# Moving half of a depthwise convolution behind the first attention turns, and a silu by Ln and Exp

**Profiler page.** How to read it: one execution, slowest core, us unless ns; L and a number is a source line. 1 busy time by engine, 2 the same in 40 slices (tenths; PEclk the granted TensorE clock), 3 DMA queues, 4 the chain that set the end, 5 groups by cost and what they waited for, 6 DMA issues and landing times.

```text
span 2082.0 us, 21098 instructions
## 1 busy us (share of the span) xinstructions
PE 1865.3 (90%) x8704; PEld 867.0 (42%) x8704; DVE 479.8 (23%) x945; ACT 195.8 (9%) x390; POOL 15.0 (1%) x30
## 2 busy tenths in 40 slices
PE   7998999999987959999988989989889889889897
PEld 4545445444444435443442433433433424334332
DVE  2453345224338240101101101101101011011011
ACT  2130014101135110000000000000000000000000
POOL 0000000100000000000000000000000000000000
PEclk9899799999997977999999999999999999999999
DMA  6102020134110615999999999999999999999998
GB/s 237 45 0 81 0 81 1 41 109 119 61 41 1 278 56 218 425 425 425 425 425 425 426 426 426 425 425 426 425 426 426 426 424 425 426 425 426 426 425 348
DMA packets 82037, 598.54 MB, mean 287 GB/s; under 512 B 8825, under 2 KB 18169, under 8 KB 32713
## 3 DMA queue, kind: packets, MB, share of 16 engines
q1 hardware_dynamic: 81992, 597.93, 69.6%
HBM read 591.38 MB, written 2.10 MB: 285 GB/s over the span
## 4 chain that ended last, share of the span: by engine, by line
PE 66%; DMA 25%; DVE 5%; ACT 2%; issue 1%; SPq 0%; DVEq 0%; ACTq 0%
DMA arena<-in_w 25%; PE PS L1208 21%; PE PS L1676 14%; PE PS L1645 11%; PE PS L1633 6%; PE PS L1688 3%; PE PS L1508 1%; PE PS L1665 1%; PE PS L1331 1%; PE PS L1391 1%; DVE arena L785 1%; PE PS L1261 1%; PE PS L1421 1%; PE PS L1405 1%; DVE arena L1180 1%
## 5 line engine op out<-in xcount | busy, mean ns | idle before, releaser
L1645 PE MATMUL PS<-arena 128*64 128x512 f32 (+1 forms) x3072 | 636.3, 563 | 90.2 <-DMA arena<-in_w 90.2
L1208 PE MATMUL PS<-arena 128*128 128x512 f32 (+6 forms) x1168 | 447.9, 543 | 3.9 <-DVE arena L996 1.4
L1645 PEld LDWEIGHTS PS<-arena 128*64 128x64 f32 x3072 | 210.8, 137 | 517.8 <-issue 365.5
L1676 PE MATMUL PS<-arena 128*64 128x512 f32 x1408 | 308.6, 596 | 20.3 <-ACT arena L696 19.7
L1208 PEld LDWEIGHTS PS<-arena 128*128 128x128 f32 (+1 forms) x1168 | 210.3, 194 | 226.0 <-issue 216.1
L1676 PEld LDWEIGHTS PS<-arena 128*64 128x64 f32 x1408 | 120.5, 138 | 197.3 <-issue 172.0
L1169 DVE TENSOR_TENSOR arena<-arena,PS 128x1408 f32<-128x1408 f32 x16 | 25.9, 1622 | 706.0 <-PE PS L1645 706.0
L1633 PEld LDWEIGHTS PS<-arena 128*128 128x128 f32 x1024 | 122.1, 201 | 10.3 <-issue 10.3
L1633 PE MATMUL PS<-arena 128*128 128x64 f32 x1024 | 124.3, 285 | 1.2 <-DVE arena L1158 1.2
L694 ACT ACTIVATE arena<-PS 128x1408 f32<-128x1408 f32 x16 | 21.5, 1344 | 731.2 <-PE PS L1645 731.2
L1688 PE MATMUL PS<-arena 64*128 64x512 f32 x256 | 77.1, 629 | 12.6 <-DVE arena L1180 12.6
(11 more groups left out here) (242 smaller groups left out, 906.3 us busy)
## 6 DMA issues: line engine op xcount, KB each, us to landing
arena<-in_w SPq DMA_DIRECT2D x384, 1408.0 KB, 34.2
arena<-in_w_in SPq DMA_DIRECT2D x5, 2048.0 KB, 8.2
arena<-in_w_in SPq DMA_DIRECT2D x8, 1024.0 KB, 6.6
arena<-in_w_out SPq DMA_DIRECT2D x4, 2048.0 KB, 8.4
arena<-arena SPq DMA_DIRECT2D x64, 67.5 KB, 2.2
arena<-in_tab SPq DMA_DIRECT2D x1, 2304.0 KB
arena<-in_w_in SPq DMA_DIRECT2D x1, 2176.0 KB, 18.6
arena<-in_x SPq DMA_DIRECT2D x4, 512.0 KB, 6.5
```

Of the source, the lines that this page charges most:

```text
L1208: i = pe.matmul(dst, lhs(k), rhs(k), start=k == 0, stop=k == KD - 1)
L1645: i = pe.matmul(PS[64 * f:64 * f + 64, bank + c // 512, 0:w], XE[:, k, :], slot[:, f * FH + c:f * FH + c + w], start=k == 0, stop=k == KD ...
L1676: ins = pe.matmul(PS[64 * d:64 * d + 64, 6, :], HT[:, j, 64 * f:64 * f + 64], W2R[:, f, j, d * 512:(d + 1) * 512], start=f == 0 and j == 0 ...
```

**Old kernel.**

| | us |
|---|---|
| time, median of 3 | 2083.11 (2082.53 to 2084.12) |
| time of the profiled execution | 2083.84 |
| its span | 2082.0 |
| TensorE busy in the span | 1865.3 (90%) |
| VectorE busy | 479.8 (23%) |
| ScalarE busy | 195.8 (9%) |
| q and k projections, with the convolution | about 490 to 574 |
| second attention, 16 turns | 596 to 688 |
| experts' loop | from about 797 to the end |

**Reference program.**

```python
q, k, v = heads(z[..., 0:A]), heads(z[..., A:2*A]), heads(z[..., 2*A:3*A])   # A = 512, 8 heads of 64; q, k normed and roped
attn = mix of three dilated attentions       # the kernel: one softmax over all 512 keys with a table of log counts
# the convolution branch: CONV_WIDTH = 512 channels, 31 taps
u = a * sigmoid(b)
u = depthwise_conv(u, dw_w, 31 taps, pad 15) + dw_b
mu = mean(u, channels); xc = u - mu
u = xc * rsqrt(mean(xc * xc) + EPS) * ln_g + ln_b
conv = silu(u)
x = x + concat([attn, conv]) @ w_out
x = x + expert_choice_moe(rms_norm_2(x))     # 16 experts, d_ff 2816
```

**Patch.** Convolution blocks 0 and 1 stay in the projections; blocks 2 and 3 run in halves behind the transposes of the attention's turns 0 to 3, both into bank 7. `LN_AT` goes from 0 to 5, so that the layer norm lies in turns 5 to 13. Its silu was an addition, a reciprocal and a product on VectorE. It becomes a clamped addition on VectorE, Ln and Exp on ScalarE (exp(-ln(1 + e))), and the product on VectorE one turn later.

```diff
             def conv_out(b):
                 act.wait_ge(s["conv_psum"], b + 1)
-                act.activation(CA[:, b, :], PS[:, 2 + b % 2, :], ACT.Identity, bias=prm_c("dwb", b)).then_inc(s["cv_done"], 1)
+                act.activation(CA[:, b, :], PS[:, 2 + b if b < 2 else 7, :], ACT.Identity, bias=prm_c("dwb", b)).then_inc(s["cv_done"], 1)
...
-                if i >= 3 and i % 2 == 1:
+                if i in (3, 5):
                     conv_out((i - 3) // 2)
             zT_out(2 * NT - 1)
-            conv_out(3)
...
+                if n in (2, 4):
+                    conv_out(1 + n // 2)
...
+                if LN_AT + 4 <= n < LN_AT + 8:
+                    j = n - LN_AT - 4
+                    act.wait_ge(s["ly_one"], j + 1)
+                    own(act.activation(SCB[j % 2], SCB[j % 2], ACT.Ln))
+                    own.settle()
+                    act.activation(SCB[j % 2], SCB[j % 2], ACT.Exp, scale=-1.0).then_inc(s["ly_sig"], 1)
...
                 if LN_AT + 4 <= n < LN_AT + 8:
                     j = n - LN_AT - 4
                     dve.wait_ge(s["ly_exp"], j + 1)
-                    silu(SCB[j % 2], CA[:, j, :], YT2[:, 4 + j, :]).then_inc(s["y2_done"], 1)
+                    dve.tensor_scalar(SCB[j % 2], SCB[j % 2], 1.0e18, 1.0, ALU.min, ALU.add).then_inc(s["ly_one"], 1)
+                if LN_AT + 5 <= n < LN_AT + 9:
+                    j = n - LN_AT - 5
+                    dve.wait_ge(s["ly_sig"], j + 1)
+                    dve.wait_ge(s["ly_ready"], j + 1)
+                    dve.tensor_tensor(YT2[:, 4 + j, :], SCB[j % 2], CA[:, j, :], ALU.mult).then_inc(s["y2_done"], 1)
...
-            def conv(b):
+            def conv(b, q0, q1):
...
-                for q in range(NQ):
+                for q in range(q0, q1):
...
-                if i < 2 * NT and i % 2 == 1:
-                    conv(i // 2)
+                if i in (1, 3):
+                    conv(i // 2, 0, NQ)
...
                 turn_p2(n)
+                if n < 4:
+                    conv(2 + n // 2, (n % 2) * NQ // 2, (n % 2 + 1) * NQ // 2)
...
-LN_AT = 0
+LN_AT = 5
```

More of the change, by code:

```diff
@@ L290, in build @@
         p2_done pt2_psum pt2_evA pv2_psum ps2_ready yt2_evac cv_done mean_psum cen_done lsq_done
-        var_psum lv_ready lrs_done ly_ready ly_exp y2_done op2_psum xo2_done rstat idd_ready h2n_ready h2_ready h2T_psum h2T_ready lg_psum
+        var_psum lv_ready lrs_done ly_ready ly_exp ly_one ly_sig y2_done op2_psum xo2_done rstat idd_ready h2n_ready h2_ready h2T_psum h2T_ready lg_psum
         lg_sub lg_exp aff_ready affT_psum tk_ready tkT_psum gates_ready sel_ready gx_psum xe_ready s1_done hh_done
@@ L1495, in turn_z @@
                 ins.then_inc(s["zT_psum"], 1)
-            def conv(b):
[L1499 to L1504, removed]
-                for q in range(NQ):
+            def conv(b, q0, q1):
+                bank = 2 + b if b < 2 else 7
+                if q0 == 0:
+                    pe.wait_ge(rg_in[b], 16 * 4 * SH)
+                    pe.wait_ge(s["dwd_ready"], b + 1)
+                    if b < 2:
+                        pe.wait_ge(s["cu_done"], 4)
+                    else:
+                        pe.wait_ge(s["cv_done"], b)
+                for q in range(q0, q1):
                     for i in range(4):
                         n = q * 4 + i
-                        ins = pe.matmul(PS[CG_W * i:CG_W * (i + 1), 2 + b % 2, :], DWD[b][:, n * CG_W:(n + 1) * CG_W],
+                        ins = pe.matmul(PS[CG_W * i:CG_W * (i + 1), bank, :], DWD[b][:, n * CG_W:(n + 1) * CG_W],
                                         RG[4 * b + i][:, SH * q:SH * q + S], start=q == 0, stop=q == NQ - 1, skip_group_check=True)
-                ins.then_inc(s["conv_psum"], 1)
+                if q1 == NQ:
+                    ins.then_inc(s["conv_psum"], 1)
             for i in range(3 * NT):
```

**Effect.** About level: a run takes 0.19% less time than it did.

| | before | after |
|---|---|---|
| time, median of 20 | 2082.84 us | 2079.26 us |
| lowest to highest | 2078.75 to 2084.47 | 2074.47 to 2080.83 |
| ratio | | 0.9981, 95% interval 0.9974 to 0.9987 |
| span of the profiled execution | 2082.0 | 2078.7 |
| VectorE busy | 479.8 | 466.5 |

The change takes 3.6 us off, 0.19% of the time. VectorE loses 13.3 us of work, four reciprocals of 3.35 us; ScalarE gains 5.0, eight activations of 0.63 us. Only a quarter of what VectorE lost came off the time.

The account below looks back on a forecast made before the run. TensorE was taken to bound the projections and plain attention turns, VectorE the layer norm's turns. 0.7 us for the move and 3.3 for the silu made 4.0 us less: 2079.1 us, range 2075.5 to 2082.5.

Parts of the forecast that it names:

- The move of the two blocks is worth nothing to about 1 us: Projections and attention turns 0 to 3: moving convolution blocks 2 and 3 alone gains nothing to about 1 us.
- the 0.7 that the forecast put into its sum: Projections and attention: the gain counted for the move in the total of 4.0 us less.
- 14.0 us out and 14.0 in: Two blocks of 7.00 us leave the projections; half a block in each of turns 0 to 3 adds 3.5 us.
- VectorE's 4.4 us of silu per turn don't come off whole: Layer norm's turns: addition, reciprocal and product take 4.4 us, but ScalarE's work joins the chain; four turns gain 3.3 us.
- 0.75 us each and the fourth 1.0: Silu's turns: three gain 0.75 us each, the fourth, without the scale and affine, about 1.0; together 3.3 us.
- the 7.1 that the forecast added up: A silu turn after the change: VectorE's and ScalarE's steps in series, with hops about 7.1 us, against 7.85 before.
- The gain passes on to the end: Behind the attention: the experts' weights begin to load when it ends, so the gain reaches the kernel's end.
- The strongest way to slower: After the layer norm: TensorE's clock stays low into the output projection, ScalarE's queue stretches convolution turns; 2086 us; slower 0.07.
- ScalarE's queue stretching the convolution's turns: Attention turns with half blocks: ScalarE's queue lengthens them, together with a low TensorE clock giving 2086 us; slower 0.07.

**Why the prediction was right, and where it was not.**

The forecast was 2079.1 us, 4.0 us less; measured were 2079.26 against 2082.84, 3.6 less. The main cause is the silu's shorter turns: in the whole change the attention's four turns with the silu fell from 30.21 to 27.72 us, 2.49 of the 3.74 us by which the output projection starts earlier. The move brought the other 1.25. With the new silu alone the kernel took 2079.32 us against 2083.21, as much of a gain as with the whole change; in its profile the turns give 2.5 us of that too, and 0.9 come from TensorE's clock, which stood at its higher level for one group of transposes ahead of the router. With the move of blocks and layer norm alone the kernel took 2086.99, 3.8 us more than before.

- *The move of the two blocks is worth nothing to about 1 us, because TensorE has no gap in the plain turns.* Right for the whole change. The projections became 14.4 us shorter, and four turns with a half block each took 6.67 us where a plain one takes 3.28, 13.6 us more together. With three quarters of the halves' matmuls left out, each half fell from 3.57 to 0.99 us and the output projection came 10.3 us earlier, four times the difference. Of the 1.25 us, some 0.6 are not this arithmetic but TensorE's clock, low for one group of values in the kernel before (1.68 us against 1.09). That leaves about 0.65 for the 0.7 that the forecast put into its sum. But the forecast's own terms were 14.0 us out and 14.0 in, which is nothing; its 0.7 had no working, and that it fits is luck.
- *VectorE's 4.4 us of silu per turn don't come off whole, since ScalarE's Ln and Exp follow the addition in series with the attention's exponentials.* The mechanism was right. The term was mis-sized: 3.3 us forecast, 2.49 measured. The forecast gave three turns 0.75 us each and the fourth 1.0; they gave 1.07, 0.08, 0.09 and 1.25. Missed was a wait for a buffer. ScalarE's exponential of blocks 2 and 3 reuses one of two buffers, which is free only after the product two blocks earlier, and the change puts this product at the end of that very turn. With a buffer of its own for each block the second and third of these turns took 6.77 and 6.78 us in place of 7.77 and 7.76. The four turns together then fell by 4.5 us, more than the 3.3 forecast: without the wait each turn was 0.3 us shorter than the 7.1 that the forecast added up, so two errors partly cancelled.
- *The gain passes on to the end.* Right: the first expert's matmuls began 3.76 us earlier, counted from the first convolution block, and the time fell by 3.58.
- *The strongest way to slower: TensorE's clock, low in the layer norm's turns, has three turns left to recover in and stays low into the output projection.* It did not happen in the profiled execution of the whole change, where the granted clock was 1.00 from 671 us through the first matmuls of the output projection. It did happen in the move alone: 0.50 from 677 to 690 us, 16.85 us from the end of the silu's turns to the output projection where the whole change has 12.99, and 22.67 us for the first 48 matmuls of the projection in place of 20.87. The forecast treated this as a small risk. Its price of 2086 us, for the whole change, is 6.9 above its own middle and can't be set against the move alone, which lacks the silu's gain; there the clock cost 3.9 us in the last turns and 1.8 in the projection's first matmuls, 5.7 together. The other part of this rival, ScalarE's queue stretching the convolution's turns, did not appear: 6.67 us each, with TensorE going from one group straight to the next. The likelihood looks too low: of five kernels with the late layer norm and all of the convolution, four had the low clock in part or whole, and moving the layer norm alone, with every block in its old place, cost 3.4 us.

The sum thus held partly by offsetting terms: the silu gave 0.8 us less than forecast and the clock in the kernel before 0.6 more. The parts don't add up. Silu alone (-3.9) and move alone (+3.8) would make zero, and the whole measured -3.6; what lies between is mostly the clock in the last three turns, 3.9 us. The Trainium skill, page "TensorE: Matmul & The Clock Gate", section "What's actually happening", says that this clock has two levels and follows how busy TensorE has been of late. The two levels agree with these traces (1.98 and 1.09 us for the same values). That a busier TensorE keeps the clock agrees inside the layer norm's turns, where extra matmuls raised the granted clock from 0.67 to 1.00. In the last turns that does not tell the kernels apart: behind the extra matmuls the granted clock went to 0.50 in the four microseconds from 672, after four in which TensorE was busy for 2.02, while with the whole change it stayed at 1.00 after four (672 to 676) in which TensorE was busy for 2.12. Why the clock is up in the last three turns of one kernel and down in those of another, with the same work in them, stays open. Each kernel has one trace, but the loss is not that of one execution: the mean granted clock of the whole program was 0.961 to 0.965 in all 11 executions with the move alone and 0.965 to 0.969 in all 20 with the whole change.

That the reciprocal was worth removing is plain from its row: 3.35 us where an addition on the same tile takes 0.42, eight times. The Trainium skill, page "VectorE: DVE Perf Modes", section "First, the fixed hardware budget", says that a reciprocal is an iterative division with a repeat count of 8. The trace agrees that it is costly, but these rows don't show the price of a repeat: against the product on the same tile (0.69 us) the ratio is 4.9 and not 8.

**What to carry to other kernels.**

When an operation moves from one engine to another inside a pipelined turn, add up the new chain across both engines, and look at each buffer that the step reuses: a product put one turn later was the release of a buffer needed in that turn, and cost two turns 1.0 us each. Work moved out of a stage in which TensorE has no gap gains only if it lands where TensorE waits; here these were the layer norm's turns, where 2.6 us of extra matmuls a turn cost nothing, and the halves landed ahead of them. When a stretch in which TensorE waits is moved closer to one that TensorE bounds, read the granted clock of the latter too: here moving the layer norm alone five turns later cost 3.4 us, and its trace shows the clock below 1.00 in the three turns and the matmuls behind it.

**What the runs showed of the hardware that was not expected.**

- The granted clock can be 0.50 for more than 12 us in turns where TensorE goes from one group to the next (677 to 689.8 us in the move alone, TensorE busy for 9.72 of 12.80 us), and the same turns run at 1.00 in the whole change (675 to 684.5 us, busy for 5.46 of 9.50). At the low clock a plain turn takes 4.98 us (from 677.24 to 682.22), at full clock 3.23 (from 676.25 to 679.48 in the whole change).
- Removing a wait of 1.98 us from the layer norm's chain gained nothing (2080.0 us, 3.2 below before, where the change with the wait has 3.6): 2.3 us came back at the lower clock behind it.
- 2.6 us of extra matmuls per turn, in turns that VectorE bounds, cost nothing there and raised the granted clock from 0.67 to 1.00.
- The code ahead of the change differed by up to 5.8 us between profiled executions of kernels that are the same there: the first convolution block began at 494.65 us before, at 494.90 with the whole change and at 489.14 with the silu alone.
